# Sum of squares of each RMSNorm moved into the matmul loop that produces its input

## What was changed

A class `NormStream` holds a norm's three banks and a list of pending tiles. In the loop that writes the last value of `x` before a norm (the `w_out` loop, the pool mixer's matmul loop, the last hidden group of `w2`), `begin()` reserves three banks, and `tile_done(m, s)`, called behind VectorE's add of each tile, emits that tile's Square on ScalarE and, two tiles later (`LAG = 2`), its ones matmul on PE. `next_bank()` leaves out reserved banks, so that these loops rotate over five. `norm()` then only flushes the ones matmuls that are left. A second edit is in `norm()` itself: the three subs go one after the other through Sqrt, reciprocal and their 16 z operations, where before all three reciprocals came first. Norm 0, whose x comes from the load, keeps its separate loop.

```diff
@@
+        reserved = set()
+
         def next_bank():
...
+                if b not in reserved:
+                    return b
...
+        class NormStream:
+            LAG = 2
...
+            def begin(self):
+                self.banks = [next_bank() for _ in subs]
+                reserved.update(self.banks)
...
+            def tile_done(self, m, s):
                 c0, n = subs[s]
                 qi = state["sq"]
                 state["sq"] = (qi + 1) % NSQ
                 S.op("act", act_fn(sq[qi][:, :n], x[:, m, c0:c0 + n], AF.Square), [X[m][s]], [SQ[qi]])
-                S.op("pe", mm_fn(ps[:, banks[s], :n], ones[:, :], sq[qi][:, :n], m == 0, m == KC - 1),
-                     [SQ[qi], ONES], [BANK[banks[s]]])
+                self.pending.append((m, s, qi))
+                while len(self.pending) > self.LAG:
+                    self._mm(*self.pending.pop(0))
...
+        def norm(vec_idx, mode, ns=None):
...
+            ns.flush()
...
             for s, (c0, n) in enumerate(subs):
...
+                reserved.discard(bank)
                 S.op("dve", (lambda c0, n, rsx: lambda e: e.reciprocal(out=rbuf[:, c0:c0 + n], in_=rsx[:, :n]))(c0, n, rsx),
                      [RSX], [RB[s]])
-            if mode == "stats":
-                return
-            for s, (c0, n) in enumerate(subs):
+                if mode == "stats":
+                    continue
                 for m in range(KC):
...
                         tt(x[:, m, c0:c0 + n], ps[:, bank, :n], x[:, m, c0:c0 + n], ALU.add,
                            [BANK[bank], X[m][s]], [X[m][s]])
+                        ns.tile_done(m, s)
```

More of the change, by code:

```diff
@@ L254, in build_program @@
         state = {"bank": 0, "slab": 0, "stage": 0, "sq": 0, "rt": 0, "alt": 0}
+        reserved = set()
         def next_bank():
-            b = state["bank"]
-            state["bank"] = (b + 1) % 8
-            return b
+            while True:
+                b = state["bank"]
+                state["bank"] = (b + 1) % 8
+                if b not in reserved:
+                    return b
         def alt_eng():
@@ L353, in load_pass, with __init__, _mm @@
                     copy_op(alt_eng(), hist[:, 4 * m4:4 * m4 + 4, :], src_, [BANK[bank]], [HIST])
[L355 to L361, removed]
+        class NormStream:
+            LAG = 2
+            def __init__(self):
+                self.banks = None
+                self.pending = []
+            def begin(self):
+                self.banks = [next_bank() for _ in subs]
+                reserved.update(self.banks)
+            def _mm(self, m, s, qi):
+                n = subs[s][1]
+                S.op("pe", mm_fn(ps[:, self.banks[s], :n], ones[:, :], sq[qi][:, :n], m == 0, m == KC - 1),
+                     [SQ[qi], ONES], [BANK[self.banks[s]]])
+            def tile_done(self, m, s):
                 c0, n = subs[s]
@@ L365, in norm, with flush @@
                 S.op("act", act_fn(sq[qi][:, :n], x[:, m, c0:c0 + n], AF.Square), [X[m][s]], [SQ[qi]])
-                S.op("pe", mm_fn(ps[:, banks[s], :n], ones[:, :], sq[qi][:, :n], m == 0, m == KC - 1),
-                     [SQ[qi], ONES], [BANK[banks[s]]])
+                self.pending.append((m, s, qi))
+                while len(self.pending) > self.LAG:
+                    self._mm(*self.pending.pop(0))
+            def flush(self):
+                while self.pending:
+                    self._mm(*self.pending.pop(0))
+        def norm(vec_idx, mode, ns=None):
+            if ns is None:
+                ns = NormStream()
+                ns.begin()
+                for s in range(NSUB):
+                    for m in range(KC):
+                        ns.tile_done(m, s)
+            ns.flush()
+            rsb = [(rtb[0], RT[0]), (rtb[1], RT[1]), (rs, RS)]
+            assert NSUB <= 3
             for s, (c0, n) in enumerate(subs):
-                bank = banks[s]
+                bank = ns.banks[s]
                 rsx, RSX = rsb[s]
@@ L399, in e_copy, with mixer_conv @@
             return S.op(eng, lambda e: e.tensor_copy(out=out_, in_=in_), reads, writes)
-        def mixer_conv(p):
+        def mixer_conv(p, ns):
             csb, ub, cvb = mixb[0:2], mixb[2:4], mixb[4:6]
@@ L459, in mixer_conv, with mixer_pool @@
                            [BANK[bank], X[m][s]], [X[m][s]])
-        def mixer_pool(p):
+                        ns.tile_done(m, s)
+        def mixer_pool(p, ns):
             zbs, pa, pb = mixb[0:2], mixb[2:4], mixb[4:6]
@@ L522, in mixer_pool, with ffn @@
                             ALU.mult, ALU.add, [BANK[bank], X[m][s], CVEC], [X[m][s]])
-        def ffn(l):
+                        ns.tile_done(m, s)
+        def ffn(l, ns):
             def w1_group(g, b):
@@ L541, in w1_group, with w2_group @@
                                [BANK[bank], RT[ri]], [SCR[b * HG + hc][s]])
-            def w2_group(g, b):
+            def w2_group(g, b, last=False):
+                if last:
+                    ns.begin()
                 for q in range(D // c.SC2):
@@ L561, in ffn @@
                 w2_group(g - 1, (g - 1) % 2)
-            w2_group(NG - 1, (NG - 1) % 2)
+            w2_group(NG - 1, (NG - 1) % 2, last=True)
         store_toks = []
@@ L598, in build_program @@
             load_pass(p)
[L599 to L607, removed]
+            norm(0, "z")
+            ns = NormStream()
+            mixer_conv(p, ns)
+            norm(2, "z", ns)
+            ns = NormStream()
+            ffn(0, ns)
+            norm(1, "stats", ns)
+            ns = NormStream()
+            mixer_pool(p, ns)
+            norm(3, "z", ns)
+            ns = NormStream()
+            ffn(1, ns)
+            norm(4, "final", ns)
             store_pass(p)
```

## The computation

```python
def rmsnorm(x, g):
    r = lax.rsqrt(jnp.mean(x * x, axis=-1, keepdims=True) + EPS)
    return x * r * g

for i in range(DEPTH):                       # DEPTH = 2
    z = rmsnorm(x, mix_norm[i])
    x = x + (short_conv_mixer(z) if i == 0 else pool_mixer(z))
    x = x + relu(rmsnorm(x, ffn_norm[i]) @ w1[i]) ** 2 @ w2[i]
return rmsnorm(x, final_norm)
```

## Where the time went without the edit

| | us |
|---|---|
| median of 3 runs (5396.56 to 5398.95) | 5398.46 |
| the profiled execution | 5397.45 |
| its span, slowest core | 5395.9 |
| spans of the 8 cores | 5387.2 to 5395.9 |
| PE busy | 4937.5 (92%) |
| VectorE (DVE) busy | 1975.4 (37%) |
| ScalarE (ACT) busy | 698.8 (13%) |

### Its profile

One profiled execution on the slowest core, in us unless ns is written; L12 is line 12 of the kernel. 1 busy time (PEld: TensorE's weight loads), 2 busy tenths in 40 slices (PEclk: granted clock), 3 DMA queues, 4 the chain that ended last, 5 costly groups with the idle time before them and its releaser, 6 DMA issues.

```text
span 5395.9 us, 84807 instructions; the slowest of 8 cores (5387.2 to 5395.9 us)
## 1 busy us (share of the span) xinstructions
PE 4937.5 (92%) x32192; PEld 3167.6 (59%) x32192; DVE 1975.4 (37%) x3514; ACT 698.8 (13%) x1579; POOL 337.4 (6%) x332
## 2 busy tenths in 40 slices
PE   5999899999946999999779998999999379999997
PEld 3666466666623666666446664666666146666664
DVE  4222333333365333333542223333333653333334
ACT  2110211000012111000221102110000121110002
POOL 0000000000000000000000000000000000000000
PEclk7999899999977999999879998999999689999997
DMA  5665466666514555555436564555554045555652
GB/s 104 72 77 71 49 77 72 78 71 75 75 16 48 74 75 74 76 72 78 99 85 78 71 77 50 71 79 71 75 75 71 8 53 73 77 73 73 77 72 74
DMA packets 539234, 379.98 MB, mean 70 GB/s; under 512 B 5972, under 2 KB 534612, under 8 KB 534612
## 3 DMA queue, kind: packets, MB, share of 16 engines
q0 software_dynamic: 533632, 339.76, 50.4%
q1 hardware_dynamic: 5209, 34.79, 1.9%
HBM read 696.95 MB, written 17.32 MB: 132 GB/s over the span
## 4 chain that ended last, share of the span: by engine, by line
PE 88%; DVE 7%; issue 2%; DMA 2%; ACT 1%; DVEq 0%; ACTq 0%; SPq 0%
PE ps L294 88%; DVE z L289 3%; DMA work<-xin 1%; DVE work L499 1%; DVE work L289 1%; DVE x L289 1%; PE ps L297 1%; ACT sq L277 1%; DMA out<-work 1%; DVE rbuf L373 1%; DVE work L285 0%; ACT rt L277 0%; DVE work L399 0%; ACT rs L277 0%; DVE work L282 0%
## 5 line engine op out<-in xcount | busy, mean ns | idle before, releaser
L294 PE MATMUL ps<-z,slab 128*128 128x350 bf16 (+1 forms) x17280 | 2625.2, 315 | 310.3 <-DVE z L289 157.6
L294 PEld LDWEIGHTS ps<-z,slab 128*128 128x128 bf16 x17280 | 1690.8, 98 | 1240.5 <-issue 318.3
L294 PE MATMUL ps<-scr,slab 128*128 128x350 bf16 (+1 forms) x13824 | 2063.1, 311 | 0.0
L294 PEld LDWEIGHTS ps<-scr,slab 128*128 128x128 bf16 x13824 | 1340.9, 97 | 717.3
L285 DVE TENSOR_TENSOR x<-ps,x 128x350 f32<-128x350 f32 (+1 forms) x1632 | 852.7, 522 | 1189.0 <-PE ps L294 1187.2
L285 DVE TENSOR_TENSOR scr<-ps,rt 128x350 bf16<-128x350 f32 (+1 forms) x768 | 401.5, 523 | 1440.3 <-ACT rt L277 1440.3
L277 ACT ACTIVATE rt<-ps 128x350 f32<-128x350 f32 (+1 forms) x788 | 363.3, 462 | 2960.8 <-PE ps L294 2909.0
L304 POOL DMA_DIRECT2D slab<-w x256 | 258.0, 1008 | 3759.2 <-PE ps L294 3759.2
L277 ACT ACTIVATE sq<-x 128x350 bf16<-128x350 f32 (+1 forms) x480 | 190.9, 482 | 760.1 <-PE ps L294 472.9
L294 PE MATMUL ps<-sq,ones 128*128 128x350 bf16 (+1 forms) x480 | 163.2, 367 | 27.2 <-ACT sq L277 7.8
L285 DVE TENSOR_TENSOR work<-work,ps 128x350 f32<-128x350 f32 (+2 forms) x112 | 52.2, 466 | 334.0 <-PE ps L294 330.6
(11 more groups left out here) (36 smaller groups left out, 466.6 us busy)
## 6 DMA issues: line engine op xcount, KB each, us to landing
slab<-w POOLq DMA_DIRECT2D x256, 1024.0 KB, 11.0
slab<-w_in POOLq DMA_DIRECT2D x48, 1024.0 KB, 11.4
work<-xin SPq DMA_DIRECT2D x16, 1024.0 KB
slab<-w_out POOLq DMA_DIRECT2D x16, 1024.0 KB, 10.8
out<-work SPq DMA_DIRECT2D x15, 1024.0 KB
slab<-pool_w POOLq DMA_DIRECT2D x8, 512.0 KB, 6.2
out<-work SPq DMA_DIRECT2D x1, 960.0 KB
work<-xin SPq DMA_DIRECT2D x2, 200.0 KB
```

What stands on the lines that cost most here:

```text
L294: return lambda e: e.matmul(out_, lhsT, rhs, start=start, stop=stop)
```

## Expected

PE bounds the kernel, 92% busy; the rest is serial ScalarE and VectorE stretches at the norms. 59.1 + 10.3 - 4.8 = 64.6 us off 5397.45 gives 5332.9, with the runs' median 1.0 higher: 5334 us, range 5320 to 5354.

## On the chip

Change in run time: -1.1%.

Over 10 runs of each, the change takes 0.989 of the time of the kernel before (95% interval 0.9877 to 0.9902). The median of the change's other runs is 5336.3 us (5334.72 to 5339.12), against 5334 forecast; the profiled execution has a span of 5336.7 us on its slowest core, 59.2 less than before, against 64.6 forecast.

A forecast was written before the change was run, and what follows sets the result against it.

The forecast's parts named there:

- The stretch of ScalarE: Six norms behind `w_out` and `w2`: 17.95 us of serial Squares becomes 1.40 plus 6.70 on PE, 59.1 us saved.
- The price of a ones matmul: Streamed `w_out` and `w2` loops: PE pays 0.149 us for each of 45 ones matmuls, 6.70 us per norm.
- (a): Streamed ones matmuls expose their weight loads, 0.096 us each, giving back 34 us: 5368 us; chance 9%.
- (d): In-stream ones matmuls run at 0.387 us as in the separate loop, costing 86 us: 5420 us, slower; chance 2%.
- The pool mixer: Pool mixer's loop ahead of norm 3: streaming at 0.795 us per tile saves 6.4 and 3.9 us, together 10.3 us.
- the chain: Pool mixer's loop: from group end through add and Square to ones matmul takes 1.64 us, setting a 0.795 us period.
- The order inside a norm: Eight norms of mode z and final: z reading a just-issued reciprocal costs 0.2 us three times each, 4.8 us lost.
- Rival (b): Six norms ahead of `w1` or `w_in`: PE's clock returns later, one more cold group each, 14 us, 5348; chance 8%.
- Rival (c): Pool mixer's loop: short PE waits hold the clock at 0.50, costing 58 us, 5392 us, almost no change; chance 3%.

## Review

### Why the prediction was right

**The stretch of ScalarE.** Forecast 17.95 to 1.40 us in six norms, less 6.70 for PE: 59.1 us. Measured by the medians over cores: tails from 18.3 to 1.7 us (99.5 us in six), bodies longer by 6.4 (38.3 in six), 61.2 us in all. The price of a ones matmul, taken from three that were ready, held to within 5%, and doubling them showed that it is paid in full: rivals (a) and (d) are out. A step of the streamed `w2` loop is 1.34 us as forecast, and from its last add to the first Sqrt it is 1.13 us:

```profile
1521.83 0.31 PE L298 MATMUL ps<-sq,ones 128*128 128x350 bf16 x1
...
1523.17 0.31 PE L298 MATMUL ps<-sq,ones 128*128 128x350 bf16 x1
...
1526.19 0.52 DVE L289 TENSOR_TENSOR x<-ps,x 128x349 f32<-128x349 f32 x1 [0.82 <-PE ps L298]
...
1527.32 0.80 ACT L281 ACTIVATE rt<-ps 128x350 f32<-128x350 f32 x2
```

With the 0.27 from a group's end to its add that is the 1.40 us forecast. Only norm 2 of pass 0 has 1.68; its median tail is 0.28 longer than that of the other five.

**The pool mixer** is the term that was mis-sized: 10.3 us forecast, 5.5 measured. The mechanism was right, since a longer lag removed PE's waits and more buffers did not. Two of its numbers were not. With a period of 0.833 the chain is 3 x 0.833 - 0.745 = 1.75 us long, not the 1.64 that I had put together from single steps; over 42 tiles that is 1.6 us a pass. And in pass 0 the time before held the 2.35 us gap of one core, which the median over cores has not. Together that is 5.5 us, somewhat more than the 4.8 missing.

That the clock cost there about what was forecast is luck. The forecast took 4.7 us at 0.50 in each pass. In the change, from the end of PE's first wait, it was 5.6 to 5.9 us on six cores and 2.7 and 2.9 on two in pass 0, and 2.6 to 3.4 on all eight in pass 1. The first 5 us behind that wait in pass 0, on core 0 and on core 6 (columns as in the earlier trace rows):

```profile
1617.22:1622.22 5.00, 4.95 (x23) 2.71 (x24) 2.09 (x5) 1.82 (x4) 0.00 (x0) 0.71 0.01 2
1619.23:1624.23 5.00, 5.00 (x18) 2.60 (x19) 1.36 (x3) 1.83 (x4) 0.00 (x0) 0.50 0.00 0
```

**The order inside a norm**: forecast a loss of 4.8 us, measured 6.3. Apart from the wait, a reciprocal between z operations lasts 2.34 us instead of 2.28.

**The clock.** Rival (b), a later return of the clock, did not come: in norm 2, pass 0, the third sub's 107 matmuls took 17.89 us where 107 x 0.149 = 15.94, 1.9 us lost against 2.8 before, and the six bodies grew by 6.4 us on average where the ones matmuls alone were put at 6.7, which leaves no room for a cold group more. Rival (c) did not come either: in the warm part of the pool loop PE waits about 0.09 us per tile, at clock 1.00. The Trainium skill's TensorE: Matmul & The Clock Gate, section "A second HAM failure mode: psum-queue depth-cycling", would have short idles between groups swing the clock; here the trace does not agree, with 29.32 us of PE records in 30.00 us at 1.00.

With 61.2 + 5.5 - 6.3 the stages give 60.4 us, the span of the slowest core 59.2. The errors of the three terms, +2.1, -4.8 and -1.5, cancelled in part, so the total is nearer than the pool term alone. The time, 5336.3 against 5334, came nearer still, by luck: the forecast counted from 5398.46, the median of the first three runs, and over all runs in the ratio that median is 5396.0.

### What to carry to other kernels

Work that runs as a serial stage because a buffer is freed late in another engine's list can be moved into the loop ahead of it, and is then worth the stage less what the loop's busiest engine pays; count that price at full pitch, and give the work to an engine with room if there is one. For a lag in such a loop, add up the whole chain of engines and compare it with the lag times the shortest loop's period, since a lag that is ample behind 16 matmuls is short behind 4. Read the parts of one change apart: here one edit won and the other, in the same function, lost 6 us unseen.

### What the runs showed of the hardware that was not expected

A reciprocal with an independent operation behind it and one whose result is read next differ by 0.25 us on VectorE: 2.19 us from its start to the z operation's in the earlier trace rows, 2.44 in the profile after (576.02 to 578.46). That is a tenth of the operation, 24 times in the kernel. And what lies ahead of norm 0 differed by up to 2.5 us in pass 0 between kernels that do the same there, as much as some of the effects looked for, and by 1.7 us among four kernels on one chip (74.8 to 76.5 us up to the first reciprocal); stages had to be compared, not totals. The same holds for the clock behind a wait of PE: the same instructions in the same execution had it back after 2.7 us on one core and after 5.9 on another, so a stage at a mixed clock is read over all cores.
